# Second model block: tokens in two chunks of 256 instead of 256, 128 and 128

## The edit

Stage E takes the chunks (0, 1) and (2, 3). The products of blocks 2 and 3 with `win2` are of 256 columns, and the two blocks share one set of loads of `win2` and of the output weights (`wout2`). The chunk's norms, buffers and waits follow, and the planned times of stage E and the table `LATE` (some 260 lines on each side, left out here) are new.

```diff
-CHUNKS_E = [(0, 1), (2,), (3,)]
+CHUNKS_E = [(0, 1), (2, 3)]
...
     T_N_E = [1495.451, 1511.451, 1763.941, 1865.873]
-    T_PREP = [1523.451, 1778.151, 1883.562]
-    T_HEADS = [[1546.451, 1556.451, 1574.451, 1592.451], [1823.052, 1830.5, 1836.086, 1845.396], [1911.267, 1919.744, 1927.968, 1935.643]]
-    T_REST = [1602.451, 1854.701, 1945.604]
-    T_CHOICE = [1528.451, 1562.451, 1823.978, 1892.734]
...
+    T_PREP = [1523.451, 2065.0]
+    T_HEADS = [[1546.451, 1556.451, 1574.451, 1592.451], [2096.0, 2112.0, 2128.0, 2144.0]]
+    T_REST = [1602.451, 2162.0]
+    T_CHOICE = [1528.451, 1562.451, 2094.0, 2206.0]
...
-        return [fiP.at(c - 1, 1)] if c else [slP.at("sc", 1, 1, 3, hh // 2)]
+        return [fiP.at(0, 1), fiP.at(1, 1)] if c else [slP.at("sc", 1, 1, 3, hh // 2)]
...
-        return [spP.at("zb", 0, 3), hdP.at("z", 0, 3), spP.at("iq", 0, 3), spP.at("baw", c - 1)]
+        return [spP.at("zb", 0, 3), hdP.at("z", 0, 3), spP.at("iq", 0, 3), spP.at("baw", 0), spP.at("baw", 1)]
...
-        return bankL if CHUNKS_E[ci][0] == NB - 1 else bankM
+        return bankL if CHUNKS_E[ci][-1] == NB - 1 else bankM
+
+    def norm_bank(b):
+        return bankL if b == NB - 1 else bankM
...
-    sq_c = [pT[:, 0:TM], dgb[1][:, :], dgb[1][:, :]]
+    sq_c = [pT[:, 0:TM], X[1][:, 0:TM]]
...
-            e.wait_ge(*stg["m1"].at())
-            e.wait_ge(*spV.at("ckv", ci - 1))
+            e.wait_ge(*exV.at("u", 1, NB - 1, NE - 1))
         e.do.activation(sq_c[ci], ps[:, bank.of("ckv", ci), 0:T], ACT.Square).then_inc(*spA.put("sq", ci))
...
-    OUT_E = [0, 0, 1, 2]
+    OUT_E = [0, 0, 1, 1]
...
-        og, last_block = OUT_E[b], b != 0
+        og, last_block = OUT_E[b], j == 1
```

More of the change, by code:

```diff
@@ L439, in layer_stack_kernel @@
     T_N_E = [1495.451, 1511.451, 1763.941, 1865.873]
-    T_PREP = [1523.451, 1778.151, 1883.562]
-    T_HEADS = [[1546.451, 1556.451, 1574.451, 1592.451], [1823.052, 1830.5, 1836.086, 1845.396], [1911.267, 1919.744, 1927.968, 1935.643]]
-    T_REST = [1602.451, 1854.701, 1945.604]
-    T_CHOICE = [1528.451, 1562.451, 1823.978, 1892.734]
-    T_SPARSE = [[1627.451, 1631.451, 1635.451, 1639.451], [1687.451, 1691.451, 1697.451, 1702.451], [1864.947, 1868.559, 1872.18, 1875.792], [1966.962, 1972.006, 1977.07, 1982.114]]
@@ L445, in layer_stack_kernel @@
-    T_DELTA = [1605.451, 1665.451, 1856.563, 1946.251]
-    T_FINISH = [1705.451, 1757.451, 1903.422, 2011.985]
+    T_PREP = [1523.451, 2065.0]
+    T_HEADS = [[1546.451, 1556.451, 1574.451, 1592.451], [2096.0, 2112.0, 2128.0, 2144.0]]
+    T_REST = [1602.451, 2162.0]
+    T_CHOICE = [1528.451, 1562.451, 2094.0, 2206.0]
+    T_SPARSE = [[1627.451, 1631.451, 1635.451, 1639.451], [1687.451, 1691.451, 1697.451, 1702.451], [2184.0, 2188.0, 2192.0, 2196.0], [2234.0, 2238.0, 2242.0, 2246.0]]
+    T_DELTA = [1605.451, 1665.451, 2164.0, 2209.0]
@@ L447, in layer_stack_kernel @@
+    T_FINISH = [1705.451, 1757.451, 2220.0, 2262.0]
     LATE = [
         [
-            [-400, 1.8, 1.36, 11.54, 11.51, 8.82, 17.1, 10.05, 3.11, -3.94, -9.63, -8.67, -1.3, .9, -1.09, 5.66], [42, 72.3, 71.76],
-            [60.12], [7.3], [-9.76], [13.47], [-18.83, -16.38, -13.93, -11.38, -10, -4.72, -5.71, -1.28, 1.42],
-            [-11.93, -7.15, -4.84, -1.53, 2.36, 5.62, 4.63, 7.04, 7.97], [.43, 2.23, 5.5, 7.04, 6.89, 9.19, 8.19, 10.6, 11.29],
[13 rows of a table removed]
-            [-7.66, -7.23, -6.53, .21, 13.29, 18.44, 17.7, 20.51, 20], [9.75, 14.98, 15.41, 15.94, 43.68, 52.29, 51.54, 55.36, 61.41],
[9 rows of a table removed]
@@ L475, in layer_stack_kernel @@
-            [94.26, 99.35, 99.12], [-6.82, -4.25], [83.54, 83.65], [64.81, 75.61], [52, 51.46], [-5.18, .14], [81.01, 81.12],
[46 rows of a table removed]
-        ],
-        [
-            [4.5, 8.98, -13.73, -2.37], [7.75, 8.42], [3.99], [42.1, 72.26, 74.17], [7.51], [-4.51], [13.41],
-            [-18.3, -17.16, -15.85, -15.96, -15.24, -13.71, -10.84, -8.52, -5.54, -3.58, 1.61],
-            [-11.4, -10.24, -6.62, -6.46, -2.62, -1.09, -.78, 3.84, 4.8, 5.1, 8.53],
-            [.96, 3.02, 3.57, 4.27, 7.01, 9.56, 9.88, 8.36, 8.54, 8.93, 12.37],
[9 rows of a table removed]
-            [106.97, 105.41, 104.06], [104.63, 114.64, 112.66], [103.81, 111.25, 121.95], [-7.36, -.95], [-23.38, -10.88], [-5.08, -6.12],
[16 rows of a table removed]
-            [-6.87, -4.04], [78.18, 85.91], [51.66, 51.12], [-5.24, .35], [80.96, 81.33], [41.59, 40.23],
[38 rows of a table removed]
-        ],
@@ L594, in layer_stack_kernel @@
-        [
[6 rows of a table removed]
-              -46.4, -47.22], [.1, 4.29], [8.27, 5.38, 11.85, 10.99, 42.77, 41.9, 41.74, 41.51, 71.48], [161.92], [62.75],
-            [-17.24, -16.93, -15.51, -15.97, -17.35, -10.5, -8.18, -5.21, -5.43, -1.53, 2.84],
-            [-10.32, -10.01, -6.27, -6.47, -2.62, .06, 5.08, 5.32, 5.3, 6.96, 9.38],
[6 rows of a table removed]
-            [128.39], [135.06], [124.58], [113.6], [111.35], [110.24], [110.5], [107.3], [106.12], [107.66], [104.06], [-.15], [-12.68],
-            [-6.17, -5.27], [-9.09], [2.67], [-7.98, -8.34],
-            [-5.7, -4.67, -4.37, -6.62, -5.44, -5.15, -4.11, -.65, 3.06, 6.67, 10.13, 13, 16.76],
[86 rows of a table removed]
-        ],
@@ L700, in layer_stack_kernel @@
-        [
-            [6.52], [-5.5], [12.42], [-35.25], [-72.8], [25.3], [43.86], [-38.61], [0, -16, -30.83], [3.27, 3.52, 3.77, 4.02, 2.83, 3.08,
-              3.33, 3.58, 13, 13.26, 13.51, 13.76, 12.97, 13.23, 13.48, 13.73, 18.56, 18.81, 19.07, 19.32, 11.51, 11.76, 12.02, 12.27,
-              4.57, 4.82, 5.07, 5.32, -2.48, -2.23, -1.98, -1.73, -7.2, -6.95, -6.7, -6.45, .16, -17.89, -19.75, -21.6, -17.76, -19.62,
[7 rows of a table removed]
+            [-400, 1.8, 1.36, 19.51, 19.06, 16.37, 18.62, 15.58, 8.64, 1.59, -4.09, -3.13, 4.23, 6.44, 4.45, 11.2], [19.1, 69.91, 69.38],
@@ new lines, in layer_stack_kernel @@
+            [24.85], [12.83], [.8], [-7.36], [-11.28, -10.85, -8.4, -5.84, -4.46, .82, -.18, 4.25, 6.96],
+            [-6.39, -1.61, .69, 4.01, 7.9, 11.16, 10.16, 12.57, 13.5], [5.97, 7.77, 11.03, 12.57, 12.42, 14.72, 13.73, 16.13, 16.82],
[9 rows of a table added]
+            [-7.3, -7.19], [-2.69, -2.58], [2.82, 3.57], [5.82, 4.78], [-14.85, -14.74], [13.12, 13.23], [.72, 1.47], [3.84, 2.8],
+            [.49, .82, 1.15, 1.99, -1.68, -.85, 1.48, 2.09], [4.54, -.09, 3.4, 2.15], [-12.09, -6.22, 14.01, 53.84], [6.97], [2.91],
[52 rows of a table added]
+              -4.35, -4.65, -4.54, -4.53, -3.52, -3.81, -1.72, -1.71, -1, -1.29, .77, 2.33, 4.31, 5.35, 5.66, 6.17, 7.26, 7.98],
@@ new lines, in layer_stack_kernel @@
+            [.31, .69, 1.07, 1.44, 1.82, 2.73], [-3.4, -.36, .24, 2.63], [-2.19, 2.69, 7.09, 8.52], [-5.22, 1.72, 6.38, 6.75],
+            [-2.55, 2.3, 4.73, 4.94], [-38.67, -36.62, -36.9, -32.34, -32.62, -32.65, -32.93, -32.24],
+        ],
+        [
+            [4.5, 16.53, -8.19, 3.17], [7.75, 8.42], [3.99], [-47.04, 69.88, 69.35], [13.05], [6.05], [-3.9],
+            [-10.75, -9.61, -9.07, -9.18, -8.45, -6.93, -5.31, -2.99, -.01, 1.95, 7.15],
+            [-5.86, -4.71, -1.08, -.93, 2.92, 4.44, 4.75, 9.37, 10.33, 10.63, 14.07],
[10 rows of a table added]
+            [-7.36, 6.6], [-13.7, -.32], [5.48, 4.44], [-14.9, -2.19], [13.07, 13.44], [3.5, 7.37],
+            [1.02, 1.35, 1.68, 2.52, -1.15, -.32, 2.01, 2.62], [4.65, .01, 3.64, 2.97, 8.88], [-11.98, -6.12, 24.65, 58.36, 68.22],
[46 rows of a table added]
+            [1.07, 1.82, 1.71], [-2.87, 0, -.4, .45], [.44, 1.15, 2.65, 7.3], [-.41, -1.02, 5.6, 6.58], [1.21, .61, 4.89, 5.04],
+            [-38.75, -36.7, -36.98, -32.42, -31.81, -30.82, -31.43, -31.68],
+        ],
@@ new lines, in layer_stack_kernel @@
+        [
[6 rows of a table added]
+              -49.44, -50.27, -51.09], [.1, 4.29], [15.82, 10.91, -177.24, -178.1, -36.81, -37.68, -47.39, -46.48, 21.46], [172.42],
+            [40.61], [-9.69, -9.38, -8.72, -9.18, -10.57, -4.97, -2.65, .32, .1, 4.01, 8.37],
+            [-4.79, -4.48, -.74, -.93, 2.91, 5.59, 10.62, 10.85, 10.84, 12.49, 14.91],
[88 rows of a table added]
+              -4.69, -4.35, -4.34, -4.23, -4.36, -3.51, -3.5, -1.21, -1.34, 1.23, .63, 2.49, 6.37, 8.34], [1.74, 2.68],
+            [-3.23, .13, 2.49], [-.34, 1.11, 8.38], [-1.71, -.89, 6.61], [.85, .73, 5.51],
+            [-38.51, -36.46, -36.74, -32.18, -31.57, -30.58, -31.03, -31.44, -31.12, -27.14, -23.03, -19.18],
+        ],
@@ L711, in layer_stack_kernel @@
+        [
+            [12.05], [5.06], [-4.9], [-89.22], [-76.67], [-133.71], [50.98], [-37.14], [0, -16, -144.75], [3.27, 3.52, 3.77, 4.02, 2.83,
+              3.08, 3.33, 3.58, 20.97, 21.22, 21.47, 21.72, 20.53, 20.78, 21.03, 21.28, 20.09, 20.34, 20.59, 20.84, 17.04, 17.3, 17.55,
+              17.8, 10.1, 10.35, 10.61, 10.86, 3.05, 3.3, 3.55, 3.81, -1.67, -1.42, -1.17, -.91, 5.69, -12.36, -14.21, -16.07, -12.23,
[7 rows of a table added]
         ],
@@ L1940, in act_norm_e @@
         yield when + 8
-        B = bank_of(ci).of("norm", key, 1)
```

(16 more changed lines are left out.)

## What the kernel has to compute

```python
def reference(x, ...):
    x = first_block(...)     # two layers, each a mixer and a PEER expert layer (gathers of 64 experts a token)
    return second_block(x, ...)

def second_block(x, c, ...):
    ...
    h = rmsnorm(x, g_pre[layer]) * (1.0 + scale[:, None, :]) + shift[:, None, :]
    proj = h @ w_in[layer]                                  # 1024 x 3792
    (qkv_a, z_a, b_a, a_a, q_b, ckv, z_b, iq, ik, iw) = jnp.split(proj, list(SPLIT_OFFSETS), axis=-1)
    o_a = gated_deltanet(qkv_a, z_a, b_a, a_a, ...)         # chunked recurrence over the tokens
    o_b = dsa_sparse_attention(q_b, ckv, iq, ik, iw, ...)   # scores, top-k of the keys, attention
    mix = jnp.concatenate([o_a, o_b], axis=-1) @ w_out[layer]
    x = x + gate[:, None, :] * rmsnorm(mix, g_post[layer])
```

## Baseline

| | |
|---|---|
| time, median of 3 runs | 2326.36 us (2318.88 to 2336.54) |
| the profiled execution's own time | 2351.21 us |
| its span | 2349.3 us |
| TensorE matmul busy | 1893.7 us (81%) |
| VectorE busy | 1474.7 us (63%) |
| ScalarE busy | 729.9 us (31%) |
| GpSimd busy | 1133.5 us (48%) |
| DMA, mean | 330 GB/s, 774.85 MB |

### Profiler output for the unedited kernel

The page is one execution under the profiler, slowest core; times in us unless marked ns, Lnnn a source line. Parts: engine busy times, 40 slices in busy tenths (PEclk is TensorE's granted clock), DMA queues, the critical chain, the costliest instruction groups (busy, mean ns, idle before and its releaser), DMA issues.

```text
span 2349.3 us, 28299 instructions
## 1 busy us (share of the span) xinstructions
PE 1893.7 (81%) x10272; PEld 1260.9 (54%) x10272; DVE 1474.7 (63%) x3734; ACT 729.9 (31%) x1882; POOL 1133.5 (48%) x1028
## 2 busy tenths in 40 slices
PE   6999956889886687887559978766289877999998
PEld 3798645657452354443126555431166654577786
DVE  2488688745548774547885345386768657557463
ACT  3565123445222111320021243101025423246262
POOL 0000044655666766666766557576765556640000
PEclk8998986889898898998779989987589998999999
DMA  9999677898998999999999979999999988995360
GB/s 392 384 364 398 238 283 246 314 366 321 368 358 330 349 402 381 381 376 342 361 345 408 409 280 336 330 359 382 339 354 390 362 309 310 339 409 199 126 239 13
DMA packets 213459, 774.85 MB, mean 330 GB/s; under 512 B 23868, under 2 KB 24776, under 8 KB 213320
## 3 DMA queue, kind: packets, MB, share of 16 engines
q0 software_dynamic: 147456, 536.94, 61.2%
q1 hardware_dynamic: 65864, 236.11, 25.8%
HBM read 770.80 MB, written 2.16 MB: 329 GB/s over the span
## 4 chain that ended last, share of the span: by engine, by line
PE 44%; DVE 16%; DMA 12%; POOL 10%; issue 10%; another core or an unknown queue 4%; ACT 4%; SPq 0%; DVEq 0%; POOLq 0%; ACTq 0%
PE ps L772 17%; POOL gat L1530 10%; PE ps L1637 6%; DVE gat L1549 5%; DMA gat<-in_peer_v_dram,idxv 5%; DMA gat<-in_peer_u_dram,idx 5%; PE ps L1290 3%; PE ps L1068 2%; PE ps L1705 2%; PE ps L1088 2%; PE ps L2755 2%; PE ps L2498 1%; DMA wbuf<-in_win_dram 1%; PE ps L876 1%
## 5 line engine op out<-in xcount | busy, mean ns | idle before, releaser
L1530 POOL DMA_INDIRECT gat<-in_peer_u_dram,idx x512 | 577.5, 1128 | 485.5 <-DVE ws L1382 293.3
L1530 POOL DMA_INDIRECT gat<-in_peer_v_dram,idxv x512 | 555.8, 1085 | 497.5 <-PE ps L1637 277.4
L1549 DVE CUSTOM_DVE_ANT_0 gat<-gat,X 128x1024 f32<-128x1024 f32 x512 | 614.0, 1223 | 267.8 <-DMA gat<-in_peer_u_dram,idx 215.7
L772 PE MATMUL ps<-hn,wbuf 128*128 128x256 f32 (+1 forms) x2976 | 600.5, 359 | 42.6 <-issue 9.4
L772 PEld LDWEIGHTS ps<-hn,wbuf 128*128 128x128 f32 x2976 | 508.5, 198 | 134.6 <-issue 52.0
L1637 PE MATMUL ps<-gat,spread 128*32 128x512 f32 x2048 | 402.3, 673 | 111.7 <-DMA gat<-in_peer_v_dram,idxv 91.6
L1637 PEld LDWEIGHTS ps<-gat,spread 128*32 128x32 f32 x2048 | 77.4, 117 | 359.1 <-DMA gat<-in_peer_v_dram,idxv 173.7
L1290 PE MATMUL ps<-wbuf,oT 128*128 128x512 f32 x208 | 99.1, 632 | 3.5 <-DVE oT L1266 2.3
L1157 ACT ACTIVATE ws<-ws 128x16 f32<-128x16 f32 (+6 forms) x224 | 77.6, 349 | 34.3 <-DVE ws L1224 27.6
L916 DVE CUSTOM_DVE_ANT_0 gat<-gat,row 128x1024 f32<-128x1024 f32 x64 | 76.2, 1221 | 8.8 <-DMA gat<-in_ada_dram 4.6
L772 PE MATMUL ps<-ws,wbuf 128*128 128x256 f32 x256 | 65.5, 419 | 16.9 <-DVE ws L1015 13.5
(11 more groups left out here) (371 smaller groups left out, 2628.3 us busy)
## 6 DMA issues: line engine op xcount, KB each, us to landing
wbuf<-in_win_dram SPq DMA_DIRECT2D x160, 512.0 KB
gat<-in_ada_dram SPq DMA_DIRECT2D x120, 512.0 KB, 12.6
wbuf<-in_wout_dram SPq DMA_DIRECT2D x34, 512.0 KB
wbuf<-in_pq_dram SPq DMA_DIRECT2D x32, 512.0 KB
wbuf<-in_kvw_dram SPq DMA_DIRECT2D x32, 512.0 KB
gat<-in_kvada_dram SPq DMA_DIRECT2D x16, 512.0 KB, 14.4
gat<-in_peer_u_dram,idx POOLq DMA_INDIRECT x512
gat<-in_peer_v_dram,idxv POOLq DMA_INDIRECT x512
```

The source lines that it names most:

```text
L772: i = e.do.matmul(psum, wview(name, g, kc // 2, turn)[:, kc % 2, m * P:m * P + P], src[:, kc, :], start=kc == 0, stop=kc == KC - 1)
L1530: e.do.indirect_dma_start(gat[g][:, :], None, t["peer_" + kind], bass.IndirectOffsetOnAxis(at, 0)).then_inc(*ldg[g].put(kind, l, b, *unit))
L1549: e.do.tensor_tensor_reduce(g[:, :], g[:, :], X[b % 2][:, :], 1.0, 0.0, ALU.mult, ALU.add, hid[:, e_ // 16 % 2, e_ % 16:e_ % 16 + 1]).then ...
```

## On the chip

Run time went up by 2.1%.

The changed kernel took 2384.82 us (2365.44 to 2401.61, 10 runs), the kernel before 2331.24 us in the 10 runs beside it. The ratio is 1.0208, with a 95% interval of 1.0165 to 1.0252: slower, by some 49 us (the two medians differ by 53.6 us). That it is slower is clear of the noise; whether by more than 2% is not.

A forecast was written before the change was run, and what follows sets the result against it. TensorE was taken to bound the kernel from 2050 us on; 43 + 8 + 20 + 3 - 20 gave about +54 us, to 2380 us, with 2346 to 2414 us holding it 8 times in 10.

The forecast's parts named there:

- block 2's projections, scores and norm move behind the gathers: Block 2's products wait for block 3's norm: 336 matmuls, 42.6 us, plus about 8 us of scores and norm work move.
- the last gathers end sooner: GpSimd's gathers no longer wait for TensorE's products queued behind block 2's work, and loads are fewer: some 20 us gained.
- gap between the last expert sum and block 3's normed columns: Between the last gathered product and block 3's normed columns TensorE finds little to do: about 20 us, filled by block 2 before.
- the selections of blocks 2 and 3 behind one another: On VectorE, both blocks' selections stand side by side behind the shared projection: a few us of idle, 3 in the sum.
- Wider products save nothing: On TensorE, 32 products of 256 columns took 7.17 us, 64 of 128 took 7.31 us, so width saves nothing.
- Fewer loads save little: One set of 32 tiles of 512 KB plus 8 of output weights less; after the gathers DMA queues are mostly idle.
- TensorE binds the kernel from 2050 us on: TensorE was taken as the bound: busy 27.15 of 30 us from 2100 us, 32.98 of 33 us from 2253.
- The strongest way to the other side: Gathers end 45 us sooner, norm and block 1's finish cover the gap: about 2330 us, not slower.

## Afterwards

### Why the prediction was right, point by point

The prediction was 2380 us, slower than before; the kernel took 2384.82 us, 2.1% slower (interval 1.65% to 2.52%). The main cause is the one that it named. Before, block 2 went ahead alone and its projections and scores filled TensorE while block 3's experts were being gathered. In one chunk of 256 tokens all of that waits for block 3's last expert sum. Between that sum and the end TensorE's busy time rose from 201.4 to 255.7 us and the stretch from 215.5 to 290.2 us, while its busy time over the whole kernel stayed within 5.3 us. Holding block 2 back in the old kernel, with its own loads and products of 128 columns, gave a loss of the same size within the intervals: 2401.89 us against 2335.36, ratio 1.0172 (1.0070 to 1.0274), a stretch of 296.1 us.

The forecast added up moved work, lost overlap and a gain from earlier gathers, to +54 us. Its terms, with what the runs showed in their place (the lower two entries are idle time of TensorE):

| term | predicted | measured |
|---|---|---|
| block 2's projections, scores and norm move behind the gathers | 43 + 8 = 51 us | +54.3 us of TensorE's busy time: projections 36.5 (74.0 to 110.5), scores and norm products some 7; some 6 of the rest are work that did not move but took longer at a lower clock |
| the last gathers end sooner | -20 us | -17 to -36 us, by the place of the last expert sum |
| gap between the last expert sum and block 3's normed columns | 20 us | 9.1 us of waiting in one piece |
| the selections of blocks 2 and 3 behind one another | 3 us | about 11 us, with 12 of block 3's 16 rounds left out |

- Wider products save nothing. Right. Made as halves of 128 columns from the same loads the kernel took 2397.64 us (ratio to before 1.0213, against 1.0208 of the change), and TensorE needed 115.0 us for them instead of 110.5. The Trainium skill, TensorE: Matmul & The Clock Gate, section Back-to-back issue gap, gives for streams of matmuls with their weight loads 81 ns at 128 columns and 131 ns at 512, by which wide products would be far cheaper per column. These traces do not agree for fp32: 13.98 us for 64 records of 256 columns is 218 ns each, 7.31 us for 64 of 128 columns 114 ns each.
- Fewer loads save little. Right: 21 MB less were moved, but in the stretch behind the gathers the DMA share had been 0.33 before. Holding block 2 back with its own loads cost no more than the change, within the intervals.
- The last gathers end sooner, by 20 us. About right. The last expert sum stood at 2132.6 us before, and at 2133.2 us with the old chunks and the changed plan of the earlier stages; in three profiles with the joined chunk it stood at 2097.0, 2107.2 and 2116.0 us, and with block 2 only held back at 2106.1 us. That is 17 to 36 us sooner. The single profiles spread too far to say more.
- That TensorE binds the kernel from 2050 us on was read too narrowly for the time of the gathers. From 2100 to 2130 us TensorE was busy for 27.15 of 30 us, but VectorE for 28.54, and the DMA share was 1.02. For the time behind the gathers the reading holds: TensorE was busy for 201.4 of 215.5 us.
- The gap between the last product of gathered rows and block 3's normed columns was over-sized, at 20 us. From the end of that product to the first projection passed 14.4 us, of which TensorE waited 9.1 us in one piece. The chain of the kernel after shows what lies in it: last product, VectorE's multiplication of the sums and their addition, the norm on ScalarE and VectorE, the transposing products (start, duration).

```profile
2093.78 1.92 PE ps L1623 x10
2095.72 1.25 DVE ps L1542
2096.99 1.23 DVE h L1545
2098.24 1.16 ACT hn L1912 x2
...
2101.27 1.30 DVE h L1945
2102.59 1.16 ACT hn L1920 x2
...
2104.78 3.63 PE ps L1965 x16
...
2110.05 7.14 PE ps L758 x32
```

  TensorE's wait, from the same profile (total, times, longest):

```profile
PE ps L1965 <- ACT dgn L1928: 9.1, 1, 9.1
```

  From 2098.2 to 2110 us TensorE was busy for 3.63 of 11.8 us. Its granted clock was 0.58 there, that is mostly at the lower of its levels, 1.2 GHz: 0.50 from 2098.20 to 2104.78 us, when it waited, and 0.54 in the 16 transposing products that followed. From 2110 to 2121 us, with TensorE busy for 10.95 of 11 us, it was 1.00. The Trainium skill, TensorE: Matmul & The Clock Gate, section What's actually happening, has it that an idle TensorE falls to 1.2 GHz and activity brings 2.4 GHz back; the trace agrees as far as it shows 0.50 in that wait and 1.00 behind those products. But the clock fell a second time: from 2121 to 2123 us TensorE was busy for 0.47 of 2 us, and from 2123 to 2128 us it was granted 0.50, though busy all the time. The 64 records from 2123 us on took 16.64 us against 13.98 at a clock of 1.00, which is 2.7 us.
- The selections were under-sized, at 3 us. In the kernel VectorE chooses the keys of block 3 only after block 2's attention, and in the chunk of two blocks TensorE has no projections left to fill that time. Before, block 3's own projections stood beside it: the last round of its choice began at 2243.2 us, and its projections ran until 2285.5 us. From 2310 to 2326 us VectorE was busy for 14.60 of 16 us and TensorE for 7.62. With 12 of the 16 rounds left out the stretch behind the last sum shortened by 11.5 us.
- The last two errors, one too high and one too low, cancel to a few us, and the total came out within 5 us. Part of that is luck. The moved work alone was some 44 us, not 51, and the first term is near only because other work slowed down. The stretch behind the last sum became 74.7 us longer and the last sum came 17 to 36 us sooner, so the profiles alone leave anything from +39 to +58 us.
- The strongest way to the other side, that the gathers would end 45 us sooner and that other work would cover the gap, did not come: 17 to 36 us, and the 9.1 us of waiting stayed open.

One thing must be kept out of the account. In the pair of profiles block 2's expert sum already stood 23.6 us earlier after the change (1915.2 against 1938.8 us), before the changed work begins, which is why the spans differ by 39 us where the two stretches differ by 62.7. The change's plan for the earlier stages, tried with the old chunks, gave 2345.05 us against 2335.36, ratio 1.0015 (0.9968 to 1.0062), so it doesn't explain the measured loss. Single executions spread nearly as far: three kernels whose programs are equal up to there, the changed one and the two made from it (narrow products, fewer rounds), had this sum at 1915.2, 1930.4 and 1926.1 us, and the kernel with block 2 held back, whose program up to there is that of before, had it at 1929.9 us against 1938.8.

### What to carry to other kernels

Where a stage of gathers is followed by one bound by TensorE, work on a smaller piece of the data that can start early can be worth more than wide, shared work that has to wait for the last piece. Here joining two pieces made TensorE busy for 54 us more behind the gathers, and saved loads whose cost did not show in the time. Before joining, compare two widths in the trace (here 64 records of 128 columns in 7.31 us, 32 of 256 in 7.17 us); where time goes with columns, as here, what joining saves is the loads, and the trace has to show a wait for them first. Cutting both traces at one event that both have, here the last expert sum, turns a small change of the total into its terms of opposite sign; take the event from several profiles, since here it moved by up to 19 us between the profiles of the changed kernel and its two variants.

### What was unexpected of the hardware

With fewer loads beside them the gathers did not fill the DMA queues: between the expert sums of blocks 2 and 3 the DMA share fell from 0.95 to 0.83, while the stretch shortened by 12.0 of 195.0 us. GpSimd's gathers still waited 32.9 us there for buffers that TensorE's products had to free (40.3 us before). And width is worth nearly nothing to fp32 products here: 114 ns a record at 128 columns and 218 ns at 256.
